# Attention stage of a hybrid decoder trunk: emission order, row loads, routing and sample keys rewritten

## What was changed

The pass `s4_out` and its tensor in DRAM go: the attention stage loads each row block of `h3D` once, keeps it in one of six buffers until the output product is added, and normalises and transposes it itself. `Wq`, `Wkv` and `Wo` move to the top of the memory; the nine early expert units go, and the ring's slots open after the loop, counted from the low end. Query, key and value products are evacuated to SBUF by ScalarE, in three single PSUM banks that all small steps share. Scores lie in one pair of banks, and the steps of up to five blocks are mixed within one iteration. Routing runs for blocks 0 to 4, 5 to 9, 10 to 13 and 14 to 15 and for the sample rows as waves, with the scattered stores of a wave issued together. Cached keys and values come through the SyncE queue as whole rows in float32, four samples in one transfer, and are converted by ScalarE and GpSimd; the new key is no longer put into the tile of cached ones but gets scores of its own, masked by the identity. The zero fill of `XG` moves to the start of the feed-forward stage.

```diff
+    def wave_a(self, b0, b1):
...
+        dv(lambda e: e.tensor_copy(out=mf, in_=self.mi[0:n, b0:b1, 0:2]), r=rd)
+        it = self.iota8[0:n, :].unsqueeze(1).to_broadcast([n, k, 8])
+        for c, oh in ((0, oh1), (1, oh2)):
+            dv(lambda e: e.tensor_tensor(out=oh, in0=it, in1=mf[:, :, c:c + 1].to_broadcast([n, k, 8]), op=ALU.is_equal), r=[self.misc_r])
+        dv(lambda e: e.tensor_tensor(out=ob[0:n, 0:k * 8], in0=v(2, 8), in1=v(10, 8), op=ALU.add), r=[s_r], w=[ob_r])
+        dv(lambda e: e.tensor_tensor(out=t1, in0=self.mx[0:n, b0:b1, 1], in1=self.mx[0:n, b0:b1, 0], op=ALU.subtract), r=rd)
+        S.op("act", lambda e: e.activation(out=t1, in_=t1, func=AF.Exp), w=[s_r])
+        return b0, b1, n, k, s, s_r, ob, ob_r
+
+    def wave_b(self, b0, b1, n, k, s, s_r, ob, ob_r, bk, o, xns):
...
+        pairs = lambda a: a.rearrange("p (b e) -> p b e", b=k)
+        dv(lambda e: e.tensor_copy(out=pairs(slg), in_=sx), w=[g_r])
+        for b in range(b0, b1):
+            xn, xn_r = xns[b][0:2]
+            for c in range(2):
+                S.idma(self.XG[:, :], bass.IndirectOffsetOnAxis(self.slg[0:n, 2 * b + c:2 * b + c + 1], 0), xn[0:n, :], None,
+                       "sc%d" % xns[b][2], r=[xn_r, g_r], w=[self.XG_r], part=True)
...
-        self.slot_o = [self.ring_off + 4096 * (N - 1 - i) for i in range(N)]
+        self.slot_o = [self.ring_off + 4096 * ((i + self.ring_first) % N) for i in range(N)]
...
-    def s4_out(n_, n, xn, xn_r):
-        bk = nb()
-        turn(xn, xn_r, n, bk)
-        xT, xT_r = xT4.next()
-        copy("act", xT[:, :, 0:n], turned(bk, n), [b_r[bk]], [xT_r])
-        S.dma("sp", x3D[n_ * 128:(n_ + 1) * 128, :].rearrange("p (k c) -> p k c", k=8)[:, :, 0:n], xT[:, :, 0:n], "x3s%d" % ((n_ + 1) % 17 % 4), r=[xT_r], w=[x3D_r[n_]])
...
-            s4_out(*q2)
-        q2 = nq2
         if i + 2 < NB:
...
-    PRE = 9
-    tl.ring_open(0, PRE)
-    tl.unit_issue(S, PRE - 1)
...
+        mis[0] += 1
+        return (2, 3, 7)[mis[0] % 3]
+
+    def x3_norm(n_):
         n = rowsof(n_)
-        b, r_ = x3r.next()
-        S.dma("sp", b[:, :, 0:n], x3D[n_ * 128:(n_ + 1) * 128, :].rearrange("p (k c) -> p k c", k=8)[:, :, 0:n], "x3l%d" % ((n_ + 1) % 17 % 3), r=[x3D_r[n_]], w=[r_])
-        x3t[n_] = (b, r_)
-
...
+    def x3_scale(n_):
         n = rowsof(n_)
-        b, r_ = h5r.next()
-        S.dma("sp", b[0:n, :], h3D[n_ * 128:n_ * 128 + n, :], "h5l%d" % (n_ % 4), r=[h3D_r[n_]], w=[r_])
-        h5t[n_] = (b, r_)
+        h, h_r = h5t[n_]
+        ms, rs, ms_r, rs_r, _ = mcol(n)
+        xh, xh_r = xh5.next()
+        square(h[0:n, :], xh[0:n, :], ms, n, [h_r], ms_r, xh_r)
...
+    def x3_turn(n_, n, xh, xh_r):
+        b = mb()
+        turn(xh, xh_r, n, b)
...
+    def kv_mm(n_, n, xT, xT_r):
+
...
+                last = e.matmul(bank(b, 512, n), xT[:, kc, 0:n], Wkv[:, kc, :], start=(kc == 0), stop=(kc == 7))
             return last
+        S.op("pe", fk, r=[xT_r, Wkv_r], w=[b_r[b]])
+        V = bank(b, 256, n, 256)
+        copy("act", qkf[0:n, 1024:1280], bank(b, 256, n), [b_r[b]], [qkf_r])
+        if n_ >= 15:
...
+    def q_mm(n_, n, xT, xT_r, h):
+        b = mb()
...
-        S.op("pe", fk, r=[xT_r, Wkv_r], w=[b_r[7]])
-        S.op("pe", fq, r=[xT_r, Wq_r], w=[b_r[bq], b_r[bq + 1]])
-        Q = P[0:n, bq * 512:(bq + 2) * 512]
-        K = bank(7, 256, n)
-        V = bank(7, 256, n, 256)
-        S.op("act", lambda e: e.activation(out=sqt[0:n, 1024:1280], in_=K, func=AF.Square), r=[b_r[7]], w=[sqt_r])
-        S.op("act", lambda e: e.activation(out=sqt[0:n, 0:1024], in_=Q, func=AF.Square), r=[b_r[bq], b_r[bq + 1]], w=[sqt_r])
+        S.op("pe", fq, r=[xT_r, Wq_r], w=[b_r[b]])
...
+    def qk_scale(n_, n, vb, vb_r, rs, r_):
         qh, qh_r = qhr.next()
         kk, kk_r = kkr.next()
-        S.op("dve", lambda e: e.tensor_tensor(out=ktm[0:n, :].rearrange("p (g d) -> p g d", g=4), in0=K.rearrange("p (g d) -> p g d", g=4),
-                                              in1=rs[:, 16:20].unsqueeze(2).to_broadcast([n, 4, 64]), op=ALU.mult), r=[b_r[7], r_], w=[ktm_r])
-        Q3 = Q.rearrange("p (h d) -> p h d", d=64)
...
+    def oproj(n_, OT, OT_r, half):
         n = rowsof(n_)
-        bo = pair()
+        b = mb()
...
-                    last = e.matmul(bank(bo + h, 512, n), OT[:, kc, 0:n], Wo[:, kc, h * 512:(h + 1) * 512], start=(kc == 0), stop=(kc == 7))
+            for kc in range(8):
+                last = e.matmul(bank(b, 512, n), OT[:, kc, 0:n], Wo[:, kc, half * 512:(half + 1) * 512], start=(kc == 0), stop=(kc == 7))
             return last
-        S.op("pe", fn, r=[OT_r, Wo_r], w=[b_r[bo], b_r[bo + 1]])
+        S.op("pe", fn, r=[OT_r, Wo_r], w=[b_r[b]])
+        h, h_r = h5t[n_]
+        hs = h[0:n, half * 512:(half + 1) * 512]
...
     def s_load(sg):
-        KA5 = KA.rearrange("p s (g u d) -> p s g u d", g=4, u=2)
-        VA5 = VA.rearrange("p s (g u d) -> p s g u d", g=4, u=2)
-        V05 = V0g.rearrange("p s (g u d) -> p s g u d", g=4, u=2)
-        for si in range(4):
-            s_ = sg * 4 + si
-            S.dma("pool", KA5[0:127, si, :, 0, :], ck[s_, 1:128, :].rearrange("k (g d) -> k g d", d=64), "ka%d" % si, w=[KA_r], part=(si > 0))
...
-        turn(K0s, K0s_r, NS, 4, nk=4)
-        copy("dve", k0T, turned(4, NS, 4), [b_r[4]], [k0T_r])
-
-    def s_att(sg):
-        b0 = pair()
-        for hb in range(2):
...
+    def s_extra():
+
+        def fn(e):
...
+            S.op("act", lambda e: e.activation(out=PXf.rearrange("p (a b c) -> p a b c", a=2, b=2)[:, :, hf, :], in_=bank(hf, 128, NS).rearrange("p (a c) -> p a c", a=2),
+                                               func=AF.Exp), r=[b_r[hf]], w=[PXf_r], part=(hf == 1))
+        S.op("dve", lambda e: e.tensor_tensor(out=PX.rearrange("p (h s) -> p h s", s=NS), in0=PXf.rearrange("p (h s) -> p h s", s=NS),
+                                              in1=ident[0:NS, 0:NS].unsqueeze(1).to_broadcast([NS, 16, NS]), op=ALU.mult), r=[PXf_r, c_id], w=[PX_r])
+
...
+    def s_values(sg):
+        b = mb()
+        bd = mb()
+        px = PX.rearrange("p (g j s) -> p g j s", g=4, j=4)[:, :, :, 4 * sg:4 * sg + 4]
+        pa = PA.rearrange("p (g j s) -> p g j s", g=4, j=4)
 
         def fno(e):
+            for g in range(4):
+                o = bank(b, 16, 128, g * 16)
+                e.matmul(o, vnb[:, g * 128:(g + 1) * 128], px[:, g], start=True, stop=False)
+                for si in range(4):
+                    e.matmul(o.rearrange("p (j s) -> p j s", s=4)[:, :, si], VA[:, si, g * 128:(g + 1) * 128], pa[:, g, :, si], start=False, stop=(si == 3))
             last = None
-            for si in range(4):
-                for g in range(4):
...
     for k in range(2):
-        x3_load(ord5[k])
-    s_first()
-    qk = on = ot = xn_ = lo_ = None
-    for i in range(17 + 5):
-        nq = ord5[i] if i < 17 else None
-        na = ord5[i - 1] if 2 <= i < 18 else None
-        np_ = ord5[i - 2] if 3 <= i < 19 else None
-        no = ord5[i - 3] if 4 <= i < 20 else (16 if i == 20 else None)
+        x3_norm(ord5[k])
+    s_load(0)
+    xs_ = x3_scale(ord5[0])
+    waves = {}
+    qn = qt = on = xn_ = lt = wv = None
+    pend_wave = None
+    done_l = []
+    for i in range(17 + 4):
+        a = ord5[i] if i < 17 else None
+        s_ = ord5[i - 2] if 3 <= i < 19 else None
         if i + 2 < 17:
-            x3_load(ord5[i + 2])
-        if no is not None or i == 3:
-            nn = ord5[i - 2] if 3 <= i < 19 else (16 if i == 19 else None)
-            if nn is not None:
-                h5_load(nn)
+            x3_norm(ord5[i + 2])
+        xt = x3_turn(*xs_) if xs_ is not None else None
+        xs_ = x3_scale(ord5[i + 1]) if i + 1 < 17 else None
+        lt = x_turn(*xn_) if xn_ is not None else None
+        xn_ = None
+        if s_ is not None:
+            scores(s_, 0)
+        if xt is not None:
+            vb = kv_mm(*xt)
+        if s_ is not None:
+            scores(s_, 1)
+        ot = None
         if on is not None:
             ot = o_turn(*on)
             on = None
-        elif no == 16:
-            ot = (16, OT16, OT16_r)
-        if qk is not None:
-            qk_turn(*qk)
-            qk = None
-        if i == 1:
-            s_first2()
-            s_load(0)
-        xt_ = x_turn(*xn_) if xn_ is not None else None
-        xn_ = None
-        for g in range(4):
-            if na is not None:
-                scores(na, g)
-            if g == 0 and xt_ is not None:
-                lo_ = tl.route_l(*xt_, 6, 256)
-            if g == 1 and lo_ is not None:
-                tl.route_c(*lo_, 6, 256)
-                lo_ = None
-            if np_ is not None:
-                pv(np_, g)
-            if g == 1 and ot is not None:
-                xn_ = oproj(*ot)
-                ot = None
-        if np_ is not None:
-            on = onorm(np_)
-        if nq is not None:
-            qk = qkv(nq)
+        if xt is not None:
+            q_mm(*xt, 0)
```

(200 more changed lines are left out.)

310 lines of the change are left out of this document (121 added, 189 removed).

## The computation

```python
# layer 0: conv module, dense SwiGLU, per-layer embedding; then the shared K/V
k, v = rms_norm((s @ w_k), k_norm), s @ w_v          # s = rms_norm(h, norm_kv), 4 heads of 64
# layer 1: attention over the shared K/V, window 128, 16 query heads, a sink logit per head
q = rms_norm((rms_norm(h, norm_mix) @ w_q), q_norm)
o = sink_attend(q, k, v, mask, sinks)                # prompt: blocks of 128 rows see blocks n-1 and n
                                                     # sample: 128 cached rows and the row's own new key
h = h + o @ w_o
h = h + moe_swiglu(rms_norm(h, norm_ffn), ...)       # top 2 of 8 experts, D 1024, expert width 3584
h = h + ple_term(h, p, ...)
```

## Baseline

| | us |
|---|---|
| median of 3 executions | 3570.62 (3565.59 to 3572.32) |
| the profiled execution | 3565.32 |
| its span on the slowest core | 3562.8 |
| spans of the eight cores | 3539.8 to 3562.8 |

### Its profile

The page is one execution under the profiler, slowest core; times in us unless marked ns, Lnnn a source line. Parts: engine busy times, 40 slices in busy tenths (PEclk is TensorE's granted clock), DMA queues, the critical chain, the costliest instruction groups (busy, mean ns, idle before and its releaser), DMA issues.

```text
span 3562.8 us, 44878 instructions; the slowest of 8 cores (3539.8 to 3562.8 us)
## 1 busy us (share of the span) xinstructions
PE 2537.4 (71%) x19205; PEld 1746.6 (49%) x19213; DVE 1096.7 (31%) x1860; ACT 724.3 (20%) x1058; POOL 718.7 (20%) x790
## 2 busy tenths in 40 slices
PE   4493335899899413333666469999999999999344
PEld 2252112455444202222333269888878988888111
DVE  3274554122233211023565511212112221111344
ACT  4011232111144211111323111111112211111111
POOL 1002210000011135553222111111111211110344
PEclk8596667999999755555777689999999999999677
DMA  8636111641222463543111199999978999992543
GB/s 177 119 79 131 59 60 37 168 74 27 59 90 93 106 109 11 19 24 54 63 63 69 58 172 168 180 170 154 168 121 154 177 175 181 168 166 42 140 135 103
DMA packets 420894, 384.80 MB, mean 108 GB/s; under 512 B 316984, under 2 KB 322104, under 8 KB 419696
## 3 DMA queue, kind: packets, MB, share of 16 engines
q0 software_dynamic: 330560, 233.73, 42.9%
q1 hardware_dynamic: 84848, 137.38, 13.1%
q10 hardware_dynamic: 5280, 10.75, 1.0%
HBM read 514.71 MB, written 78.47 MB: 166 GB/s over the span
## 4 chain that ended last, share of the span: by engine, by line
PE 49%; issue 13%; POOL 8%; DMA 6%; DVE 4%; ACT 2%; ACTq 1%; SPq 0%; POOLq 0%; DVEq 0%
PE pb L552 22%; PE pb L580 10%; PE pb L1358 8%; DMA arena<-cv 3%; POOL arena L149 3%; PE pb L1421 2%; POOL arena L1627 2%; DMA arena<-w_q 2%; POOL arena L825 1%; PE pb L935 1%; POOL arena L161 1%; PE pb L1751 1%; ACT arena L944 1%; ACTq L149 1%; POOL arena L954 1%
## 5 line engine op out<-in xcount | busy, mean ns | idle before, releaser
L552 PE MATMUL pb<-arena 128*128 128x0 bf16 x7168 | 793.9, 274 | 0.8 <-DVE arena L513 0.8
L552 PEld LDWEIGHTS pb<-arena 128*128 128x128 bf16 x7168 | 677.4, 98 | 114.0 <-issue 1.0
L580 PE MATMUL pb<-arena 128*128 128x0 bf16 x3584 | 404.9, 274 | 0.0
L560 DVE TENSOR_TENSOR arena<-arena,pb 128x640 bf16<-128x640 f32 x224 | 184.0, 821 | 652.3 <-PE pb L552 648.2
L580 PEld LDWEIGHTS pb<-arena 128*128 128x128 bf16 x3584 | 337.3, 98 | 55.1
L1358 PE MATMUL pb<-arena 128*128 128x413 bf16 (+1 forms) x1760 | 312.0, 341 | 19.5 <-ACT arena L1364 15.4
L559 ACT ACTIVATE arena<-pb 128x640 f32<-128x640 f32 x224 | 157.7, 704 | 617.8 <-PE pb L552 617.7
L935 PE MATMUL pb<-arena 128*128 128x128 bf16 (+1 forms) x1182 | 102.9, 253 | 252.1 <-DVE arena L1641 126.9
L1358 PEld LDWEIGHTS pb<-arena 128*128 128x128 bf16 x1760 | 172.8, 98 | 158.4 <-ACT arena L1364 15.8
L149 POOL DMA_DIRECT2D arena<-moe_gu x224 | 118.5, 537 | 609.3 <-PE pb L552 254.1
L935 PEld LDWEIGHTS pb<-arena 128*128 128x128 bf16 (+1 forms) x1182 | 86.5, 116 | 280.9 <-DVE arena L1641 129.3
(11 more groups left out here) (201 smaller groups left out, 2755.3 us busy)
## 6 DMA issues: line engine op xcount, KB each, us to landing
arena<-moe_gu POOLq DMA_DIRECT2D x224, 512.0 KB, 21.4
arena<-moe_d POOLq DMA_DIRECT2D x128, 448.0 KB, 21.6
arena<-x SPq DMA_DIRECT2D x32, 512.0 KB, 5.3
arena<-ffn_gu POOLq DMA_DIRECT2D x22, 512.0 KB, 6.6
XG<-arena ACTq DMA_DIRECT2D x1, 10240.0 KB, 37.7
arena<-XG SPq DMA_DIRECT2D x8, 1280.0 KB, 35.8
YD<-arena SPq DMA_DIRECT2D x8, 1280.0 KB, 21.7
h1D<-arena SPq DMA_DIRECT2D x16, 512.0 KB, 3.0
```

The source lines that it names most:

```text
L552: last = e.matmul(bank(b + h, HALF).shape_from_register(sr), w[:, a, kc, :], xg[:, kc, h * HALF:(h + 1) * HALF].shape_from_register(sr), s ...
L560: S.op("dve", lambda e: e.tensor_tensor(out=self.hx[:, f, :].rearrange("p (h c) -> p h c", h=2), in0=sg, in1=self.two(bU), op=ALU.mult), r ...
L580: last = e.matmul(bank(b + h, HALF).shape_from_register(sr), w[:, k, :], self.hx[:, f, h * HALF:(h + 1) * HALF].shape_from_register(sr), s ...
```

## Measured

The kernel now needs 7.2% less time.

The changed kernel takes 3315.26 us (median of four executions, 3307.96 to 3516.88) against 3569.12 us (3565.59 to 3572.32): a ratio of 0.9282, 95% interval 0.9253 to 0.9311, some 254 us less. Single executions in which the cores of a die had a lower clock, the one of 3516.88 us among them, are left out of all ratios here.

What follows compares the result with a forecast made beforehand. Between embedding pass and experts nothing heavy was held to be at its limit; GpSimd's load issue and TensorE's waits cost time. Terms of -175, -95, +25, -35 and +10 gave -270 us: 3300 us predicted, between 3220 and 3410.

Steps and rivals of the forecast that it cites:

- The reason given for it: Stretch with sample rows: GpSimd's issue of key and value loads takes 81.1 + 73.1 us; whole-row loads by another queue remove it.
- The sample iterations: Four attention iterations with sample work: about 36 us each instead of about 90, their stretch to about 200, minus 175 us.
- steady iterations of 21 us instead of 28: About fourteen attention iterations after the sample work: gain a transposition, lose most of the scaled-query wait, minus 95 us.
- TensorE's wait for scaled queries: Both attention stretches: TensorE waits 126.9 us in all before transposing queries; steady iterations were to lose most of it.
- Bursts of stores: Routing within the attention loop: bursts of scattered stores hold up GpSimd, plus 25 us.
- Weight load and embedding pass: Before attention: weight load loses about 4.6 MB of competing expert weights, the pass ending the embedding stage goes, together minus 35 us.
- Experts without early units: Start of the experts: they begin without nine units in place, plus 10 us.
- The way to no gain: Attention loop: shared banks, in-order engines make iterations some 40 us, late ring starves first expert: 3590 us; slower 0.04.

## Looking back

### Why the prediction was right in its sum and wrong in two of its terms

The forecast was 270 us less, and 254 were measured. Its terms did not come out so, and the sum is right by luck: the stretch with the sample rows lost 86 us more than forecast, and what follows up to the experts, the steady iterations and the stores, grew by 36 us where 70 were to be saved, a miss of 106 the other way.

- **Main cause.** In the kernel before, a load of cached keys or values brought 127 rows, so as to leave a partition for the new key; such a load went out as 8,128 packets (by the difference of two counts, with 512 for 128 rows), held GpSimd for 4.55 us and landed after 14.6. The change loads all 128 rows, because the new key has scores of its own. With this one shape changed in the kernel before, and queue, pieces, order and arithmetic kept, the time fell by 188 us (ratio 0.9474, 0.9431 to 0.9517), three quarters of the 254. The opposite, 127 rows in the changed kernel, was not tried.
- **The reason given for it** was half right. The prediction read the 4.6 us of one issue from the trace, and laid it on GpSimd's queue: whole rows by another queue would remove it. Putting GpSimd's queue and the 64-element pieces back into the changed kernel, with 128 rows, left it at 0.933 of the kernel before, in one execution, instead of 0.928; the issue was then 0.74 us. And whole rows by SyncE's queue in the kernel before, still 127 of them, won 124 us only: the transfers ran at 25 GB/s, with a DMA share of 0.07. The Trainium skill, page "DMA: Bandwidth & Descriptors", section "Why a DMA increments its semaphore by 16 and not by 1", says that a transfer over 127 partitions is put on one of the sixteen DMA engines, except for some that GpSimd issues. The run with SyncE's queue agrees, with that share, near a sixteenth.
- **The sample iterations were mis-sized**: 36 us each were forecast, 23 to 28 measured. The stretch that holds them lost 261 us where 175 were forecast. Rounds with sample work are about as long as the 27 us of those without, and TensorE is busy for 69% of that stretch against 55% of the steady iterations; so the sample work seems to fit into waits that the prompt blocks leave. Of what exceeds the 188 of the shape, the queue and the pieces are worth up to 28 us (with both put back the first six rounds took 155.8 us instead of 128.1); the rest came with the order and the leaner sample arithmetic, which weren't tried apart.
- **The step that failed: steady iterations of 21 us instead of 28.** The saving was to come from TensorE's wait for scaled queries. That wait, 6.5 us an iteration, went, but two others took its place, 7.5 us together, for the normalised output row and for exponentials. The iterations take 27.2 us, and 31.8 on the mean with the routing waves; ten of them grew by 37 us where 7 us each were to be saved. The work per block was judged well (TensorE 17.5 us, ScalarE 13.1 of the 14 forecast), but the sum of work does not set the round. The steps of a round wait for one another: copies of key and query products into a single buffer, squares, sums, the power operation, scaling, GpSimd's products, and only then the next block's key copy. In the changed kernel that copy stands behind a ScalarE step that waits 6.0 us for GpSimd. With TensorE's two waits moved away the kernel won 16 us, and the key copy itself then waited 6.0 us for GpSimd's last read of the buffer; a second buffer beside that took the round to 20.3 us and won 34 more. The forecast's 21 us are what the kernel does without these waits, at a granted clock of 0.92 instead of 0.77; the second buffer alone was not tried.
- **Bursts of stores, plus 25**: right in kind and near in size. With a wave's stores issued after its VectorE steps and later, 31 us went. The forecast named GpSimd alone; VectorE also waited up to 14.6 us for the stores to land.
- **Weight load and embedding pass, minus 35**: 39.5 measured up to the first key product. **Experts without early units, plus 10**: not seen there. TensorE stands idle for 35.3 us ahead of the experts before and for 35.2 after, and from first to last the experts take 1222 us and 1223. The final pass takes 6.6 us longer; that was not looked into.
- **The way to no gain**, shared banks making rounds of 40 us, did not come: only the rounds with waves, 34 to 44 us, are that long. Its 3590 us were not worked out: 17 rounds of 40 us would be 680 us, where the two stretches before took 763.

### What to carry to other kernels

Count the packets of a transfer before blaming its queue: here a load that left one partition of 128 free took 14.6 us to land and the full one 2.7, and placing the odd row over one of the 128 was worth 188 us. In a pipelined loop look for the buffer that each round writes first and reads last; with one copy of it, the round is at least as long as the chain from write to last read, however well the engines' work would overlap. A store whose index shares a dependency with later results makes those results wait for it to land, here up to 14.6 us.

### What the runs showed of the hardware

With 127 rows of four 64-element pieces, a casting load by GpSimd's queue became 8,128 packets, 64 a row (by the difference of two counts), took 4.55 us to issue and 14.6 us to land; with 128 rows, 512 packets, 0.76 us and 2.7 us. On SyncE's queue, 127 whole rows of four samples in float32 moved at 25 GB/s, and an issue behind such a load, even of 4 KB, held the queue for about 20 us; 128 rows landed in 4.6 us for keys and 5.5 for values, with an issue of 0.4 us.
